# Turning keys, normed recurrence output and the second norm by DMA, and convolution taps on VectorE

### What is the reference?

```python
def rmsnorm(x, g):
    y = x * rsqrt(mean(x * x, axis=-1, keepdims=True) + EPS)
    return y * g

for l in range(DEPTH):                                   # DEPTH = 1
    h = rmsnorm(x, norm_mix_g[l])
    q_raw, f_raw, i_raw, g_raw, c_gate, b_gate, xb, gate_a, gate_b = split(h @ w_in[l])
    # recurrence, 4 heads of 128: S_t = diag(f_t) S_{t-1} + k_t v_t^T,  o_t = S_t^T q_t, k = 1 - f
    o = hgrn2_chunkwise(silu(q_raw) * 128 ** -0.5, 1 - f, i_raw, log(f))
    y_a = (rmsnorm(o, hg_norm_g[l]) * silu(g_raw)) @ w_branch_a[l]     # norm per head
    u = c_gate * xb
    y_b = (b_gate * causal_depthwise_conv(u, conv_w[l], taps=3)) @ w_branch_b[l]
    x = x + (sigmoid(gate_a) * y_a + sigmoid(gate_b) * y_b) @ w_out[l]
    h2 = rmsnorm(x, norm_ffn_g[l])                       # the second norm
    x = x + (silu(h2 @ w_gate[l]) * (h2 @ w_up[l])) @ w_down[l]
return rmsnorm(x, norm_final_g)
```

### Which lines change?

Five things are done. (1) In blocks with tiles of 128 tokens, the keys and the normed recurrence output are turned by DMA: four transposing DMAs for one block's keys (one per head), and one for each tile of the output, with the per-head gain applied by ScalarE over the whole block afterwards. (2) The second norm is turned by one DMA a tile where the tile's height is divisible by 16, the gain then multiplied in place by VectorE. (3) In the blocks between the first and the last, the taps are one scaled ScalarE copy and two VectorE multiply-adds; ScalarE's copy of the gate is left out. (4) The first two loads of x, the load of the constants and the building of the identity come ahead of the parity branch, and the constants of the forget gate come after the first norm. Two stretches of the odd cores' merge are arranged anew. (5) DMAs of 102-row tiles are split in 96 and 6 rows, weights lie in load order, the scheduler picks banks by other rules, and the feed-forward activations are packed per block.

```diff
+        def dma_transp(xs, b_xs, gcol, dst, b_dst, t, w):
+            out = dst[:, :, t * w:(t + 1) * w]
+            P.dma("sp", lambda E: E.dma_start_transpose(out=out, in_=xs), reads=[b_xs], writes=b_dst, chan=cyc("dtr", ch_tr),
+                  nbytes=524288)
+            tt(out, out, cst[:, gcol:gcol + 8].rearrange("p (c o) -> p c o", o=1).to_broadcast([128, 8, w]), ALU.mult,
+               b_dst + [b_cst], b_dst)
+
+        ch_tk, ch_to = bufs("dtk", 4), bufs("dto", 4)
+
+        def turn(pairs, reads, writes, key, chs):
+            def go(E):
+                made = [E.dma_start_transpose(out=out, in_=in_) for out, in_ in pairs]
+                return made if len(made) > 1 else made[0]
+            P.dma("sp", go, reads=reads, writes=writes, chan=cyc(key, chs), nbytes=262144 * len(pairs), nd=len(pairs))
...
+            def taps_vec(m):
+                i = cyc("p1s", singles)
+                a_, b_a = single(i)[:, 0:T], b_T[i]
+                actf(a_, u[:, m, 0:T], AF.Copy, [b_u, b_cst], [b_a], scale=cst[:, CW + m:CW + m + 1])
+                for k in (1, 2):
+                    stt(a_, u[:, m, k:T + k], cst[:, CW + 4 * k + m:CW + 4 * k + 1 + m], a_, [b_u, b_cst, b_a], [b_a], op1=ALU.add)
                 bb = F_()
                 mm_fm(bb, sg, b_sg, m, 8, 0, hT, b_h)
...
+                tt(yb_[b][0][:, m, :], a_, bankT(bb, T), ALU.mult, [b_a, bb.buf], [yb_[b][1]])
...
+            vec = 1 <= b < NB - 1
+            for m in range(4):
+                (taps_vec if vec else taps_mat)(m)
+                yield (8 if vec else 11) * MMC
...
+            if CH == 128:
+                turn([(ktok[:, 0:nt, h * 128:(h + 1) * 128], khat[:, h, 0:T]) for h in range(4)], b_khat, [b_ktok], "dtk", ch_tk)
             c3()
             for h in range(4):
                 for y in qg(h):
                     yield y
-                tr4(khat[:, h, 0:T], [b_khat[h // 2]], ktok, b_ktok, h, nt, CH)
-                yield 0.3
+                if CH != 128:
+                    tr4(khat[:, h, 0:T], [b_khat[h // 2]], ktok, b_ktok, h, nt, CH)
+                    yield 0.3
...
-                if c % 2 == 1 or c == nt - 1:
+                if CH == 128:
+                    if c == nt - 1:
+                        ogb = og_[b][0]
+                        turn([(ogb[:, :, z * CH:(z + 1) * CH], otk[z]) for z in range(nt)], [sqs[z][1] for z in range(nt)],
+                             [og_[b][1]], "dto", ch_to)
+                        actf(ogb, ogb, AF.Copy, [og_[b][1], b_cst], [og_[b][1]], scale=cst[:, HGN:HGN + 1])
+                elif c % 2 == 1 or c == nt - 1:
...
-                        transp(xs_[0:CH, :], b_xs, G2, hTs[b], [b_hT[b][tm]], tm, CH)
+                        (dma_transp if CH % 16 == 0 else transp)(xs_[0:CH, :], b_xs, G2, hTs[b], [b_hT[b][tm]], tm, CH)
...
+        known = {}
+        odd.run(E, e, known, 0)
         pid = E.partition_id()
         with E.If(pid & 1):
-            odd.run(E, e)
+            odd.run(E, e, dict(known), 1)
         with E.Else():
-            even.run(E, e)
+            even.run(E, e, dict(known), 1)
...
-            merge((seq(halo_gen(), conv_gen(0, P1S)), 26.0), (npre(3), 2.5))
-            merge((seq(pf_gen(3), pt_gen(2), pv_gen(3)), 16.2), (norm_gen(hTs[1], mn(1)), 2.5))
-            merge((conv_gen(1, P1S), 23.4), (npre(4), 2.5))
-            merge((seq(pf_gen(4), pt_gen(3), pv_gen(4)), 16.2), (norm_gen(hTs[2], mn(2)), 2.5))
-            merge((conv_gen(2, P1S), 23.4), (norm_gen(hTs[3], mn(3)), 2.5), (pt_gen(4), 2.5))
+            merge((seq(halo_gen(), conv_gen(0, P1S)), 26.0), (seq(npre(3), norm_gen(hTs[1], mn(1))), 5.0))
+            merge((conv_gen(1, P1S), 23.4), (seq(pf_gen(3), pt_gen(2), pv_gen(3)), 12.5), (seq(npre(4), norm_gen(hTs[2], mn(2))), 5.0))
+            merge((conv_gen(2, P1S), 23.4), (seq(pf_gen(4), pt_gen(3), pv_gen(4)), 12.5), (norm_gen(hTs[3], mn(3)), 2.5))
+            drain(pt_gen(4))
```

More of the change, by code:

```diff
@@ L34 @@
 KB = 1024
-ARENA = 88 * KB + 288
+ARENA = 88 * KB
 HT_BYTES = 16 * max(TOK_EVEN, TOK_ODD)
@@ L122, in __init__ @@
         self.lead = 0
+        self.pre = []
         for e in ENGS:
@@ L137, in _add @@
         o.extra = []
+        o.nd = 1
         o.prio = o.i - self.lead
@@ L178, in dma, with mark, schedule @@
         self._add(eng, fn, reads, writes, 0.6 if eng == "pool" else 0.1, None, chan.dsem, nbytes)
-    def schedule(self, nbanks, window=48, hold=6.0):
+        self.ops[-1].nd = nd
+    def mark(self):
+        self.pre = [o.i for o in self.ops if o.eng in ("sp", "pool")]
+        for i in self.pre:
+            self.ops[i].prio = i - 1e6
+    def schedule(self, nbanks, strict, window=48, hold=6.0):
         ops = self.ops
@@ L201, in schedule @@
         left = len(ops)
+        pre_left = {e: sum(1 for i in self.pre if ops[i].eng == e) for e in ENGS}
+        pre_set = set(self.pre)
         for o in ops:
@@ L213, in pick @@
                     continue
[L214 to L217, removed]
+                if strict and not oldest:
+                    rest = [h or k <= j < k + n for j, h in enumerate(held)]
+                    if not any(not rest[j] and not rest[j + 1] for j in range(0, nbanks, 2)):
+                        continue
+                key = (not strict and n == 1 and not held[k ^ 1] and not oldest, max(bank_free[k:k + n]))
+                if best is None or key < best[0]:
+                    best = (key, k)
+            return None if best is None else (best[0][1], best[1])
         while left:
@@ L226, in schedule @@
                 cand = sorted(avail[e], key=lambda i: ops[i].prio)[:window]
+                if e == "pe" and head_pe < len(pend_pe) and pend_pe[head_pe] in avail[e] and pend_pe[head_pe] not in cand:
+                    cand.append(pend_pe[head_pe])
+                if pre_left[e]:
+                    first = min(i for i in self.pre if ops[i].eng == e and ops[i].fin is None)
+                    cand = [i for i in cand if i == first]
                 rows = []
@@ L255, in schedule @@
             avail[e].remove(i)
+            if i in pre_set:
+                pre_left[e] -= 1
             for v in o.vbs:
@@ L302, in number @@
                 if o.chan is not None:
-                    cnt[o.chan] = cnt.get(o.chan, 0) + 16
+                    cnt[o.chan] = cnt.get(o.chan, 0) + 16 * o.nd
                     self.val[i] = (o.chan, cnt[o.chan])
@@ L307, in number, with run @@
                     self.val[i] = ("P_" + e, n)
-    def run(self, E, e):
+    def run(self, E, e, known, part):
         ops, val = self.ops, self.val
-        known = {}
         own = "P_" + e
-        for i in self.order[e]:
+        npre = sum(1 for i in self.pre if ops[i].eng == e)
+        for i in self.order[e][:npre] if part == 0 else self.order[e][npre:]:
             o = ops[i]
@@ L327, in run @@
             if o.chan is not None:
-                o.fn(E).then_inc(self.sems[o.chan], 16)
+                made = o.fn(E)
+                for z in made if o.nd > 1 else [made]:
+                    z.then_inc(self.sems[o.chan], 16)
             else:
                 o.fn(E).then_inc(self.sems[own], 1)
-        if e == "sp":
+        if e == "sp" and part == 1:
             for b in self.finals:
@@ L341, in emit_both @@
     even.number()
+    assert odd.pre == even.pre
+    for i in odd.pre:
+        assert odd.val[i] == even.val[i] and odd.ops[i].deps == even.ops[i].deps
     def run(E, e):
+        known = {}
+        odd.run(E, e, known, 0)
         pid = E.partition_id()
         with E.If(pid & 1):
-            odd.run(E, e)
+            odd.run(E, e, dict(known), 1)
         with E.Else():
-            even.run(E, e)
+            even.run(E, e, dict(known), 1)
     @block.tensor
@@ L368, in _, with row_cuts, rows_start @@
         run(E, "sp")
+def row_cuts(w):
+    if max(k for k in range(1, 17) if w % k == 0) >= 12:
+        return [(0, w)]
+    m = w // 16 * 16
+    return [(0, m), (m, w)]
+def rows_start(E, out, in_):
+    made = [E.dma_start(out=out[a:z, :], in_=in_[a:z, :]) for a, z in row_cuts(out.shape[0])]
+    return made if len(made) > 1 else made[0]
 def merge(*streams):
@@ L598, in build_prog @@
             b_hpre.append(reg_group([f"hpre{i}t{t}" for t in range(4)], "arena", O_OG + i * 8192, 8192))
-        UO = O_OG + 16384 if odd else O_MG
+        UO = 16 * max(TOK_EVEN, TOK_ODD)
         u_v, b_u = area("u", UO, 4112)
@@ L663, in pair, with act_v @@
             return tokpair(i)[0][:, 0:2 * T], pair_b[i, T]
[L665 to L674, removed]
+        act_off = {}
+        at = {"arena": 0, "misc": 0}
+        for j in range(22):
+            for b in range(NB):
+                sp = "arena" if at["arena"] + 2 * TB[b] <= ARENA else "misc"
+                act_off[j, b] = (sp, at[sp])
+                at[sp] += 2 * TB[b]
+        assert at["misc"] <= 6144
+        act_b = [[reg(f"act{j}_{b}", *act_off[j, b], 2 * TB[b]) for b in range(NB)] for j in range(22)]
+        def act_v(j, b):
```

(68 more changed lines are left out.)

36 lines of the change are left out of this document (19 added, 17 removed).

### What does the profiler show before the change?

The page is one execution under the profiler, slowest core; times in us unless marked ns, Lnnn a source line. Parts: engine busy times, 40 slices in busy tenths (PEclk is TensorE's granted clock), DMA queues, the critical chain, the costliest instruction groups (busy, mean ns, idle before and its releaser), DMA issues.

```text
span 1014.9 us, 15424 instructions; the slowest of 8 cores (1009.5 to 1014.9 us)
## 1 busy us (share of the span) xinstructions
PE 974.9 (96%) x5574; PEld 526.6 (52%) x5574; DVE 435.5 (43%) x678; ACT 376.3 (37%) x668; POOL 24.6 (2%) x52
## 2 busy tenths in 40 slices
PE   0889999999999999999999999999999999999997
PEld 0435646455556554455555645555464655444455
DVE  3535467776877664566544212122221212223223
ACT  3434285948586742445534111111111111111112
POOL 2000000000000000000000000000000000000000
PEclk9999999999999999999999999999999999999999
DMA  6982405100003544334387040203003053323112
GB/s 125 237 199 46 79 1 94 33 1 2 1 1 55 113 97 112 116 119 140 124 176 150 1 84 1 43 1 64 21 5 79 2 125 125 125 106 119 63 63 59
DMA packets 18947, 78.74 MB, mean 78 GB/s; under 512 B 2224, under 2 KB 2224, under 8 KB 15792
## 3 DMA queue, kind: packets, MB, share of 16 engines
q0 software_dynamic: 6336, 33.03, 18.5%
q1 hardware_dynamic: 12393, 44.38, 13.2%
q10 hardware_dynamic: 135, 0.25, 0.1%
HBM read 93.05 MB, written 17.63 MB: 109 GB/s over the span
## 4 chain that ended last, share of the span: by engine, by line
PE 90%; DMA 4%; ACT 2%; issue 2%; DVE 1%; SPq 1%; POOL 0%; ACTq 0%; DVEq 0%; POOLq 0%
PE pf L830 60%; PE pf L1454 16%; PE pf L841 10%; DMA ring<-wall 3%; DMA ring<-xall 1%; ACT arena L806 1%; PE pf L859 1%; PE pf L1079 1%; SPq L747 0%; ACT L806 0%; PE pf L1254 0%; PE pf L1256 0%; PE pf L1215 0%; PE pf L1234 0%; PE pf L1304 0%
## 5 line engine op out<-in xcount | busy, mean ns | idle before, releaser
L830 PE MATMUL pf<-hT,ring 128*128 128x384 bf16 (+2 forms) x3200 | 607.8, 346 | 6.4 <-DMA ring<-wall 3.2
L830 PEld LDWEIGHTS pf<-hT,ring 128*128 128x128 bf16 x3200 | 311.9, 98 | 273.2 <-issue 11.3
L1454 PE MATMUL pf<-ring,arena 128*128 128x512 bf16 (+2 forms) x735 | 159.8, 373 | 0.0
L806 ACT ACTIVATE rtmp<-pf 128x512 f32<-128x512 f32 (+2 forms) x114 | 59.9, 531 | 203.2 <-PE pf L830 196.5
L1454 PEld LDWEIGHTS pf<-ring,arena 128*128 128x128 bf16 (+1 forms) x735 | 76.2, 105 | 78.1
L810 DVE TENSOR_TENSOR arena<-rtmp,pf 128x512 bf16<-128x512 f32 (+2 forms) x85 | 51.7, 609 | 143.1 <-PE pf L830 129.5
L806 ACT ACTIVATE arena<-pf 128x512 f32<-128x512 f32 (+11 forms) x145 | 77.7, 572 | 75.5 <-PE pf L830 68.8
L830 PE MATMUL pf<-arena,ring 128*128 128x512 bf16 (+2 forms) x320 | 70.8, 345 | 1.5 <-ACT arena L806 1.4
L806 ACT ACTIVATE rtmp<-hT 128x1024 bf16<-128x1024 f32 (+3 forms) x19 | 18.4, 967 | 130.7 <-DVE hT L810 130.7
L841 PE MATMUL pf<-ring,hT 128*128 128x512 bf16 (+1 forms) x272 | 62.6, 379 | 0.0
L806 ACT ACT_TABLE_LOAD x44 | 56.5, 1283 | 6.6 <-DVE sso L1262 3.7
(11 more groups left out here) (101 smaller groups left out, 572.9 us busy)
## 6 DMA issues: line engine op xcount, KB each, us to landing
ring<-wall POOLq DMA_DIRECT2D x24, 1024.0 KB, 11.4
ring<-xall SPq DMA_DIRECT2D x14, 512.0 KB, 8.7
arena<-xall SPq DMA_DIRECT2D x14, 512.0 KB, 4.4
x1spill<-arena SPq DMA_DIRECT2D x14, 512.0 KB, 3.0
hT<-x1spill SPq DMA_DIRECT2D x14, 512.0 KB, 4.4
out<-hT SPq DMA_DIRECT2D x14, 512.0 KB, 2.6
ring<-wall POOLq DMA_DIRECT2D x12, 256.0 KB, 10.6
ring<-wall POOLq DMA_DIRECT2D x6, 512.0 KB, 5.8
```

The source lines that it names most:

```text
L806: P.op("act", lambda E: E.activation(out=rs(out), in_=rs(in_), func=func, **kw), reads=reads, writes=writes, dur=dur, aset=ASET[func] if f ...
L830: last = E.matmul(pb(bk)[:, 0:ncol], lhsT=sl[:, o_:o_ + 128], rhs=rhs[:, c, :], start=(c == 0), stop=(c == kc - 1))
L1454: last = E.matmul(pb(bk)[0:CH, 0:w], lhsT=act_v(c)[:, r0:r0 + CH], rhs=rl[c], start=(c == 0), stop=(c == 21))
```

### How long did it take before?

| what | before |
|---|---|
| time, median of 3 runs | 1013.63 us (1013.42 to 1047.32) |
| time of the profiled execution | 1016.44 us |
| its span (slowest core, core 4, even) | 1014.9 us |
| spans of the 8 cores | 1009.5 to 1014.9 us |
| TensorE (PE) busy | 974.9 us, 96% |
| VectorE (DVE) busy | 435.5 us, 43% |
| ScalarE (ACT) busy | 376.3 us, 37% |
| GpSimd (POOL) busy | 24.6 us, 2% |
| mean granted TensorE clock, even cores / odd cores | 0.997 to 0.999 / 0.990 to 0.992 |

### What did the forecast say?

TensorE, busy 96% of the span, was taken to bound the kernel: 1013.6 less 22 of its work, less 4 at the start, plus 4 given back, less 2 for last transfers, about 990 us, range 979 to 1005.

### What happened to the run time?

The edit saved 1.4% of the run time.

The kernel after takes 998.82 us (median of 5 runs), against 1013.63 us (median of 5). The ratio is 0.9857, with a 95% interval of 0.9838 to 0.9877: 1.4% faster, 14.8 us. One of the five runs after and two of those before were disturbed (1068.7, 1047.3 and 1182.6 us) and are left out of the ratio.

A forecast was written before the change was run, and what follows sets the result against it.

The forecast's parts named there:

- faster by over 2%: Whole kernel: the outcome case given chance 0.6, against 0.33 for within 2% and 0.07 for slower by over 2%.
- VectorE, at 43% busy, had room for the taps: Vector taps: about 24 added VectorE multiply-adds, near 0.6 us each, most of the added work expected to hide.
- TensorE work of 25 us on an even core and some 20 on an odd one, 22 in the sum: TensorE: tap products 8.3 us, second-norm transposes 7.6, key transposes 5.0, recurrence-output transposes about 4.0 leave core 4; odd cores lose less.
- started 3 to 5 us lower: Odd cores: they lose less TensorE work but began 3 to 5 us lower, so both kinds end level.
- about a quarter busy: DMA engines: busy about a quarter, while TensorE is busy 96% of the span.
- 3 to 4 us sooner: Kernel start: first load, at 7.2 us after 4.4 us of issue, comes 3 to 4 us sooner ahead of the branch.
- give back 4 us for waits and for loads queued behind transposes: Added DMA transposes: most of the added work hides, but 4 us is lost to waits and loads queued behind transposes.
- some 14 us of products: Keys: some 14 us of products between turning and use, the other two turns still more, against 8.7 us for a load.
- The strongest way to end slower: Recurrence: slow transposing DMAs make each of four blocks wait 10 us for keys; 40 us against 26 gained, 1027 us.
- The 2 us for the odd cores' last transfers: Kernel end: 2 us taken off for the better split of the odd cores' last transfers.

### Why was the prediction right in its direction and too large in its size?

The forecast was 990 us, 24 us under before, with "faster by over 2%" the likeliest case; measured were 998.8 us, 14.8 us or 1.4% under. The range of 979 to 1005 us held it, with each of the three main terms of the sum off to the same side: what left TensorE, what the start gave, and what was given back.

**The main cause of the gain: less work on TensorE, at its own pitch.** TensorE bounds the kernel, busy 96% of the span before and after. Two of the parts pay: with turns and taps put back the kernel took 1010.7 us, with the turns alone put back 1005.1 us, and the full change takes 998.8 us. So the vector taps are worth 5.6 us and the three turns 6.2 us, and 2.3 us (against 1013.0 us for the kernel before, measured beside it) are left for start, tail and orders. Of the turns the second norm's carries all: with it alone moved by DMA, as a plain copy, and keys and recurrence output on TensorE the kernel took 998.4 us. In this stage the plain copy stands for the transposing one: from the end of the recurrence to the down projection core 3 takes 442.3 us with either, and 449.1 with the transposes on TensorE. That VectorE, at 43% busy, had room for the taps was right.

**Mis-sized: TensorE work of 25 us on an even core and some 20 on an odd one, 22 in the sum.** The runs measure this term at 17.1 us: with taps and turns on TensorE the kernel took 1010.7 us, and 993.6 us with all of them off it and plain copies, which land in time, in place of the transposing DMAs. The forecast's terms were the busy times of the groups, and these overlap with their neighbours: on core 4 before, the groups of TensorE add up to 1056 us in a busy time of 974.9. A transpose has a mean of 0.22 us in its row and is one of eight that take 0.45 us together, as the chain of waits of core 4 before shows (start, length, what):

```profile
95.19 0.45 PE pf L859 x8
95.64 3.90 PE pf L830 x24
99.54 0.45 PE pf L859 x8
99.98 0.49 PE pf L1079 x3
```

That is 0.056 us for a transpose and 0.163 for a product of 384 columns; one of 512 columns takes 0.216 us (twelve in 2.59 us on the chain of core 3 after, at 321 us). With those, an estimate, 224 transposes are 12.6 us and the 36 tap products, 4 channel groups x 3 taps x (0.216 + 0.163 + 0.163) for the three blocks of 512, 384 and 384 tokens, are 6.5 us: 19.1 us on an even core. On an odd core it is 192 transposes, 10.8 us, and 24 products of 512 columns, 5.2 us: 16.0 us. TensorE's busy time on core 3 fell by 15.2 us, on the four odd cores by 13.3 to 16.4. The middle of the two kinds, 17.5 us, agrees with the 17.1 of the runs; the forecast's 22 us was 4 to 5 us too high. The forecast also had the two kinds of cores level at the end because the odd ones "started 3 to 5 us lower". That held against core 4 alone: before, the median span of the even cores was 1011.1 us and that of the odd ones 1010.6. (The DMA engines, put at about a quarter busy, were at 32% on core 4 by the shares of their queues; nothing in the sum hung on it.) The Trainium skill, "TensorE: Matmul & The Clock Gate", section "Step-by-step: what each phase is for", says of back-to-back products that the gap is the number of streamed columns in cycles, since the drain of one lies under the next. The rows agree: 512 columns in 0.216 us is 2.4 a nanosecond.

**Wrong: the start "3 to 4 us sooner".** The early loads were read from the chain of waits of even core 4, where 4.4 us of issue stood before the first load at 7.2 us. The first load is issued at 1.1 us now, but on odd core 3 it had been issued at 2.6 us before. The first tap product of core 3 starts at 103.7 us, against 103.6 before; on the mean of four cores it comes 2.2 us sooner on the even ones and 0.3 on the odd ones. With the loads put behind the branch again, in the kernel with the turns on TensorE, it took 1005.8 us against 1005.1. A likely reason, argued and not shown by a run, is that the first 60 us are full of transfers either way: on core 3 the DMA engines are busy 0.79, 1.01 and 0.95 of the stretches to 15, 30 and 60 us, and 0.80, 1.04 and 0.87 before.

**Right in kind, low in size, and missing its place: "give back 4 us for waits and for loads queued behind transposes".** 5.2 us go to the landing of the transposes: with every transposing DMA replaced by a plain one of the same bytes, in an unchanged order of TensorE and ScalarE, the kernel took 993.6 us. The keys were not the place; TensorE's wait for the turned keys is 0.7 us on core 3 and at most 0.8 on the others. The place is the gain on the turned recurrence output, which before was part of ScalarE's copy out of PSUM and is now an instruction of its own that waits for a DMA. It stands in ScalarE's order ahead of the last block's gate work. On core 3 the transposes landed 12.9 us after the first was issued, in a stretch in which weight loads kept the DMA engines 0.91 busy. ScalarE stood 5.5 us, TensorE behind it 5.6, and the granted clock fell to 0.66 over 10 us. With plain copies the gain met its data, TensorE stood 0.2 us, the clock stayed at 1.00, and the end of the recurrence came 9.0 us earlier. Of these the core had 1.2 already at 338 us, and 5.4 are the wait: the product that waited started 6.5 us earlier. The lower clock is seen right behind it: the next two groups of eight products run from 363.52 to 369.50 us, 5.98 us, and with plain copies from 356.98 to 360.08, 3.10 us. That is 2.9 us more, of which 0.4 are made up by the end of the recurrence. The forecast had compared the time between turning and use by TensorE ("some 14 us of products" for the keys, "still more" for the output) with a load's 8.7 us; it overlooked that ScalarE had to apply the gain in between, with other work waiting behind it. The Trainium skill, "PSUM — Partial Sum Buffer", section "Engine vs sequencer instructions", says that ScalarE's queue is strictly first in, first out; the trace agrees: gate work that ran right behind the gain without a wait of its own when plain copies were used started 6.8 us later here, only when the gain was done.

**The strongest way to end slower, transposing DMAs far below plain ones and each block 10 us late for its keys, did not come.** Its first half holds for one block on each core: the last of those four transposes on core 3 took 8.7 us from issue to landing, against 3.8 us at most for the plain copies there, and the slowest on each core took 6.8 to 16.1 us against 3.9 to 9.1. Medians over core 0 are 2.5 us (keys and output) and 3.1 us (second norm), and for the second norm the two kinds cost the same.

**The 2 us for the odd cores' last transfers** were right: on core 3 the last product moved by 12.8 us and the span by 14.7, and from the last product of the down projection to the end of the span the odd cores take 9.3 to 9.7 us, against 11.4 to 11.6 before. The even cores have no tiles of 102 rows and gained nothing there. In the profiled execution an odd core is the slowest after, so it counts there; by itself it was not run.

Put together, the runs part the change so: 1013.0 less 2.3 for start, tail and orders, less 17.1 of work, and 5.2 given back, is 998.8 us (each run is a step between the last and the next, so the sum must come out). The forecast had 6 for start and tail, 22 of work and 4 given back. The 9 us between are 4.9 of overrated work, 3.7 at start and tail and 1.2 more given back, less 0.6 by which the two measurements of the kernel before differ; all three errors point the same way, so none hid another. The 2.3 us are themselves a sum of gains and losses. On odd core 3 a stall of 4.6 us in the output projection went, and it stayed gone (0.5 us) in the kernel with all turns back on TensorE, so it does not belong to the turns; on the even cores the stretch from the end of the recurrence to the down projection grew by some 2.6 us with taps and turns back. What in the orders did either was not looked for.

### What carries over to other kernels?

Take the price of an instruction that leaves a pipelined engine from the chain, where a run of equal instructions has a length, and not from a group's busy time, which here gave 25 us on an even core where the chain's pitch gives 19 and the runs 18.5. When a transfer replaces a copy, look not only at who needs the data in the end but at every instruction that must touch it on the way: an in-order engine that waits for a DMA holds all that stands behind it, so it is worth trying to put such an instruction late in that engine's order, or its work into another instruction (neither was tried here). A stage in which one turn fully pays (the second norm here) and one in which it pays nothing can lie in the same kernel, so each is to be measured alone; keys and recurrence output were measured only together here.

### What did the runs show of the hardware that was not expected?

Four transposing DMAs of 128 KB took SyncE's queue 6.2 us to issue (1.2 to 2.0 us each) and their plain counterparts 3.0 us (0.6 to 0.9 us each). The last of the four landed 8.7 us after its issue beside weight loads, the plain ones within 3.8 us at the same place on core 3; on core 0 the slowest transposing DMA took 16.1 us and the slowest plain one 7.5. Whether the transposing itself or its meeting with the weight loads made the 8.7 us is not settled by these runs.

A wait of 5.6 us on TensorE was followed by a clock of 0.66 over 10 us, and the sixteen products behind it took 2.9 us more than the same products without the wait. In the kernel with all turns on TensorE, a wait of 1.1 us in the same stretch left the clock at 1.00.
